# Two small experts last, summed in PSUM onto a residual begun there

## The edit

The two last tiles are now the ranks 11 and 15, of 64 rows each; rank 5 (104 rows) moves up to twelfth place, ahead of rank 4 (108 rows). Neither of the two is stored: both stay in `yo`, and two 0/1 matrices (`picks`) choose their rows. For chunks 0 to 2 the sum is begun in PSUM between the products of the last tile: residual times identity, plus the rows of the tile before. The gathered rows of chunks 0, 1 and 3 are added pairwise on VectorE and go through TensorE once; the final norm of chunks 0 to 2 reads PSUM. The gathers wait for the stores that are left and for the last product of the second tile from the end. The mean square and its epsilon move from VectorE into ScalarE's activations, in the second norm as in the final one, some by halves of 512 columns. The last output is stored in halves.

```diff
-VISIT = [0, 1, 12, 2, 6, 7, 13, 3, 8, 9, 14, 4, 10, 11, 15, 5]
+VISIT = [0, 1, 12, 2, 6, 7, 13, 3, 8, 9, 14, 5, 4, 10, 11, 15]
+KEPT = 2
...
-FIRST = 3
+BEGUN = 3
+PAIRED = [0, 1, 3]
...
-    ylast = ra[:, 3072:4096]
+    sumbank = [(0, 1), (2, 3), (6, 7), (4, 5), (0, 1)]
+    yover = [ra[:, 3072:4096], rb[:, 12288:13312]]
+    picks = [rb[:, 13568:13568 + NTOK], picked]
...
-        return 0 if n == NE - 1 else {P: 1, 96: 6, 64: 2}[held(cap(n))]
+        return 0 if n >= NE - KEPT else {P: 1, 96: 6, 64: 2}[held(cap(n))]
...
-            if b == 0:
-                store(b, NE - 2)
...
+            if i == TT - 1:
+                act.wait_ge(S["ssq2_ready"], i)
+                mean_root_halves(i, junk2, (x[:, i, 0:512], x[:, i, 512:D]), lambda: emptied(act, "wo", i, 0), lambda: emptied(act, "wo", i, 1),
+                                 S["ssq2_ready"], S["sqrt2_ready"])
+                return
             emptied(act, "wo", i, 1)
             if i >= 1:
                 act.wait_ge(S["ssq2_ready"], i)
-            sc.activation(junk2, x[:, i, :], ACT.Square, accum_out=ss[:, 0, i:i + 1]).then_inc(S["ssq2_ready"], 1)
-            act.wait_ge(S["ms2_ready"], i + 1)
-            sc.activation(ss[:, 1, i:i + 1], ss[:, 0, i:i + 1], ACT.Sqrt).then_inc(S["sqrt2_ready"], 1)
+            mean_root(i, junk2, x[:, i, :], S["ssq2_ready"], S["sqrt2_ready"])
+
+        def mean_root(i, to, rows, summed, rooted):
+
+            sc.activation(to, rows, ACT.Square, scale=D ** -0.5, accum_out=ss[:, 0, i:i + 1]).then_inc(summed, 1)
+            act.wait_ge(summed, i + 1)
+            sc.activation(ss[:, 1, i:i + 1], ss[:, 0, i:i + 1], ACT.Sqrt, bias=K("eps")).then_inc(rooted, 1)
+
+        def mean_root_halves(i, to, rows, half_done, parts, summed, rooted):
+
+            part = st[:, 2, i:i + 1]
+            half_done()
+            link(sc.activation(to[:, 0:512], rows[0], ACT.Square, scale=D ** -0.5, accum_out=part))
+            link(sc.activation(part, part, ACT.Identity, bias=K("eps")))
+            parts()
+            sc.activation(to[:, 512:D], rows[1], ACT.Square, scale=D ** -0.5,
+                          accum_out=ss[:, 0, i:i + 1]).then_inc(summed, 1)
...
+            sc.activation(ss[:, 1, i:i + 1], ss[:, 0, i:i + 1], ACT.Sqrt, bias=part).then_inc(rooted, 1)
...
-            act.wait_ge(S["x2_ready"], 2 * d + 2)
-            sc.activation(fy[:, d, 1, :], x[:, d, :], ACT.Square, accum_out=ss[:, 0, d:d + 1]).then_inc(S["ssq3_ready"], 1)
-            act.wait_ge(S["ms3_ready"], d + 1)
-            sc.activation(ss[:, 1, d:d + 1], ss[:, 0, d:d + 1], ACT.Sqrt).then_inc(S["sqrt3_ready"], 1)
+            halves_in = [bank[q][:, :] for q in sumbank[d]] if d < BEGUN else [x[:, d, 0:512], x[:, d, 512:D]]
+            done, n = (S["sum_ready"], 2 * d) if d < BEGUN else (S["x2_ready"], 2 * (d - BEGUN))
+            mean_root_halves(d, fy[:, d, 1, :], halves_in, lambda: act.wait_ge(done, n + 1),
+                             lambda: act.wait_ge(done, n + 2), S["ssq3_ready"], S["sqrt3_ready"])
...
-            dve.wait_ge(S["ssq2_ready"], i + 1)
-            v.tensor_scalar(ss[:, 0, i:i + 1], ss[:, 0, i:i + 1], 1.0 / D, EPS, ALU.mult, ALU.add).then_inc(S["ms2_ready"], 1)
...
-            mine = ov
-            link(v.tensor_scalar(mine, til, float(VISIT[-1]), None, ALU.is_equal))
             hots = rowhot.rearrange("p (k i) n -> p k i n", k=2)
-            link(v.tensor_tensor(hots, hots, mine.unsqueeze(3).to_broadcast([P, 2, TT, P]), ALU.mult))
-            v.tensor_tensor(hots[:, 0], hots[:, 0], hots[:, 1], ALU.add).then_inc(S["sel_ready"], 1)
+            lo, hi = hots[:, :, :, 0:64], hots[:, :, :, 64:P]
+            for mine, to, place_ in ((tt_, hi, VISIT[-2]), (ov, lo, VISIT[-1])):
+                link(v.tensor_scalar(mine, til, float(place_), None, ALU.is_equal))
+                link(v.tensor_tensor(to, lo, mine.unsqueeze(3).to_broadcast([P, 2, TT, 64]), ALU.mult))
+            link(v.tensor_tensor(lo[:, 0], lo[:, 0], lo[:, 1], ALU.add))
+            link(v.tensor_tensor(hi[:, 1], hi[:, 0], hi[:, 1], ALU.add))
+            v.tensor_copy(hi[:, 0], lo[:, 0])
+            v.tensor_copy(lo[:, 1], hi[:, 1]).then_inc(S["sel_ready"], 1)
...
-            out = ylast if turn(i, b) == NE - 1 else yo[:, b, :]
+            out = yover[b] if turn(i, b) >= NE else yo[:, b, :]
...
-        def mean_square(c):
-            dve.wait_ge(S["ssq3_ready"], c + 1)
-            v.tensor_scalar(ss[:, 0, c:c + 1], ss[:, 0, c:c + 1], 1.0 / D, EPS, ALU.mult, ALU.add).then_inc(S["ms3_ready"], 1)
-
         def inverse(c):
             dve.wait_ge(S["sqrt3_ready"], c + 1)
             v.reciprocal(ss[:, 2, c:c + 1], ss[:, 1, c:c + 1]).then_inc(S["rms3_ready"], 1)
 
         def finished(c):
+
+            inverse(c)
             dve.wait_ge(S["rms3_ready"], c + 1)
-            v.scalar_tensor_tensor(fy[:, c, 1, :], x[:, c, :], ss[:, 2, c:c + 1], bc[:, 2, :],
-                                   ALU.mult, ALU.mult).then_inc(S["out_ready"], 1)
-
-        for c in range(TT):
-            if c < FIRST:
-                dve.wait_ge(fy_in[c], 32)
-                for k in range(2):
-                    link(v.tensor_tensor(x[:, c, :], x[:, c, :], fy[:, c, k, :], ALU.add))
-            if c >= 1:
-                mean_square(c - 1)
+            for hf in range(2):
+                cols = slice(512 * hf, 512 * hf + 512)
+                rows = bank[sumbank[c][hf]][:, :] if c < BEGUN else x[:, c, cols]
+                ins = v.scalar_tensor_tensor(fy[:, c, 1, cols], rows, ss[:, 2, c:c + 1], bc[:, 2, cols], ALU.mult, ALU.mult)
+                if c == TT - 1 or hf:
+                    ins.then_inc(S["out_ready"], 1)
+
+        def paired(c):
+            dve.wait_ge(fy_in[c], 32)
+            v.tensor_tensor(fy[:, c, 0, :], fy[:, c, 0, :], fy[:, c, 1, :], ALU.add).then_inc(S["pair_ready"], 1)
+
+        def added(c):
             for hf in range(2):
                 dve.wait_ge(S["sum_ready"], 2 * c + hf + 1)
                 cols = slice(512 * hf, 512 * hf + 512)
-                v.tensor_tensor(x[:, c, cols], x[:, c, cols], bank[(2, 6, 0)[c % 3] + hf][:, :],
-                                ALU.add).then_inc(S["x2_ready"], 1)
-            if c >= 1:
-                inverse(c - 1)
-                finished(c - 1)
-        mean_square(TT - 1)
-        inverse(TT - 1)
-        finished(TT - 1)
+                v.tensor_tensor(x[:, c, cols], x[:, c, cols], bank[sumbank[c][hf]][:, :], ALU.add).then_inc(S["x2_ready"], 1)
+
+        paired(0)
+        paired(1)
+        finished(0)
+        paired(3)
+        finished(1)
+        finished(2)
+        added(3)
+        dve.wait_ge(fy_in[4], 32)
+        for k in range(2):
+            link(v.tensor_tensor(x[:, 4, :], x[:, 4, :], fy[:, 4, k, :], ALU.add))
+        finished(3)
+        added(4)
+        finished(4)
...
         pool.wait_ge(S["moe_stored"], 1)
+        pool.wait_ge(S["y_full"], 2 * (NE - 1))
...
+        def chosen(c, hf, b, start, stop):
+
+            half = slice(64 * hf, 64 * hf + 64)
+            return mm(bank[sumbank[c][hf]][:, :], picks[b][half, c * P:(c + 1) * P], yo[half, b, 0:512],
+                      start=start, stop=stop)
+
+        def begin_sum(c):
+
+            pe.wait_ge(S["y_left"], NE - 1)
+            pe.wait_ge(S["y_right"], NE - 1)
+            for hf in range(2):
+                mm(bank[sumbank[c][hf]][:, :], ident, x[:, c, 512 * hf:512 * hf + 512], start=True, stop=False)
+            for hf in range(2):
+                chosen(c, hf, 0, False, False)
...
                 gate_up_small(bank[2], w, rows)
+                if turn(i, b) == NE - 1:
+                    begin_sum(0)
                 gate_up_small(bank[3], weights(i, b, 1), rows)
...
+            if turn(i, b) in (1, 2):
+                at_q = TT * (turn(i, b) - 1)
+                pe.wait_ge(S["sel_ready"], 1)
+                pe.wait_ge(S["y_left"], turn(i, b))
+                pe.wait_ge(S["y_right"], turn(i, b))
+                for q in range(4):
+                    nc.tensor.transpose(bank[4][:, q * P:(q + 1) * P], rowhot[:, at_q + q, :], ident)
+                ins = nc.tensor.transpose(bank[5][:, 0:P], rowhot[:, at_q + 4, :], ident)
+                if turn(i, b) == 2:
+                    ins.then_inc(S["sel_full"], 1)
...
+            if turn(i, b) == NE - 1:
+                begin_sum(1)
+                pe.wait_ge(S["hidT_evac_a"], smalls(NE - 1))
+                pe.wait_ge(S["hidT_evac_d"], smalls(NE - 1))
+                begin_sum(2)
+                wd = weights(i, b, 2)
...
-            if c >= FIRST:
+            if c in PAIRED:
+                pe.wait_ge(S["pair_ready"], PAIRED.index(c) + 1)
+            elif c < BEGUN:
                 pe.wait_ge(fy_in[c], 32)
-            if c >= 2:
-                pe.wait_ge(S["x2_ready"], max(2, 2 * c - 4))
+            if c == 0 or c == BEGUN:
+                pe.wait_ge(S["y_left"], NE)
+                pe.wait_ge(S["y_right"], NE)
```

(108 more changed lines are left out.)

## The computation

```python
def rms_norm(x, g):
    xf = x.astype(jnp.float32)
    y = xf * lax.rsqrt(jnp.mean(xf * xf, axis=-1, keepdims=True) + EPS)
    return (y * g.astype(jnp.float32)).astype(x.dtype)
...
    hid = jax.nn.silu(jnp.einsum('td,edf->tef', t, w_gate)) * jnp.einsum('td,edf->tef', t, w_up)
    y = jnp.einsum('tef,efd->td', hid * gate[:, :, None].astype(hid.dtype), w_down)
...
        h2 = rms_norm(xs, norm2_g[l]) * (1.0 + sc2) + sh2
        xs = xs + g2 * grouped_moe(h2, w_router, b_router, moe_w_gate[l], moe_w_up[l], moe_w_down[l])
    y_prompt = rms_norm(xp, final_g)
    y_sample = rms_norm(xs, final_g)
```

## The kernel as it stood

| what | value |
| --- | --- |
| median of 3 runs | 693.13 us |
| profiled execution, its own time | 692.17 us |
| span of the profile | 690.3 us |
| TensorE busy | 648.1 us (94%) |
| VectorE busy | 260.8 us (38%) |
| ScalarE busy | 136.7 us (20%) |
| GpSimd busy | 157.3 us (23%) |
| HBM traffic | 267 GB/s over the span |
| DMA rate, 600 to 655 us, by slices | 385 422 298 GB/s |
| last matmul of the last tile ends | 661.96 us |
| out store of the last chunk issued | 687.33 us |

### One profiled run, no edit

How to read it: one execution, slowest core, us unless ns; L and a number is a source line. 1 busy time by engine, 2 the same in 40 slices (tenths; PEclk the granted TensorE clock), 3 DMA queues, 4 the chain that set the end, 5 groups by cost and what they waited for, 6 DMA issues and landing times.

```text
span 690.3 us, 13770 instructions
## 1 busy us (share of the span) xinstructions
PE 648.1 (94%) x5890; PEld 436.9 (63%) x5890; DVE 260.8 (38%) x546; ACT 136.7 (20%) x313; POOL 157.3 (23%) x183
## 2 busy tenths in 40 slices
PE   3899999999999999999989999999999989998875
PEld 2657546556446776544579795967687758755832
DVE  5310099910035884232368612022112111212176
ACT  6112200111146774211131010000010001001112
POOL 6127940810024541041104301000000000000050
PEclk9999999999999999999999999999999999999997
DMA  9996860606967303094196998979999999999783
GB/s 324 387 310 115 251 244 1 244 0 271 314 229 306 123 2 124 0 347 171 45 380 241 347 370 300 389 279 371 392 395 353 398 382 377 399 385 422 298 312 147
DMA packets 50736, 185.47 MB, mean 269 GB/s; under 512 B 7504, under 2 KB 9961, under 8 KB 46320
## 3 DMA queue, kind: packets, MB, share of 16 engines
q1 hardware_dynamic: 43408, 163.18, 63.6%
q0 software_dynamic: 7152, 21.32, 9.9%
q10 hardware_dynamic: 112, 0.04, 0.0%
HBM read 162.28 MB, written 22.31 MB: 267 GB/s over the span
## 4 chain that ended last, share of the span: by engine, by line
PE 85%; DMA 9%; issue 2%; DVE 1%; ACT 1%; POOL 1%; SPq 1%; POOLq 0%; ACTq 0%; DVEq 0%
PE bank L1955 17%; PE bank L1653 12%; PE bank L1778 10%; PE bank L1973 5%; PE bank L1717 5%; PE bank L1982 4%; PE bank L1658 4%; PE bank L1963 4%; PE bank L1596 4%; DMA slots<-in_moe_w_up 4%; PE bank L1614 3%; DMA slots<-in_w_ada 3%; PE bank L1812 2%; PE bank L1672 2%; PE bank L1936 2%
## 5 line engine op out<-in xcount | busy, mean ns | idle before, releaser
L1955 PE MATMUL bank<-rc,rb 128*64 128x108 f32 (+6 forms) x1536 | 89.5, 256 | 6.6 <-issue 4.7
L1955 PEld LDWEIGHTS bank<-rc,rb 128*64 128x64 f32 (+1 forms) x1536 | 87.9, 146 | 7.0 <-issue 4.5
L1653 PE MATMUL bank<-ra,slots 128*128 128x512 f32 x192 | 83.3, 594 | 0.0
L1778 PE MATMUL bank<-slots,rc 128*128 128x512 f32 x160 | 69.9, 593 | 0.0
L1653 PEld LDWEIGHTS bank<-ra,slots 128*128 128x128 f32 x192 | 36.2, 190 | 45.2 <-issue 44.3
L956 DVE SCALAR_TENSOR_TENSOR re<-re,cwT 128x670 f32<-128x670 f32 x60 | 52.3, 944 | 0.0
L610 ACT ACTIVATE rb<-bank 128x512 f32<-128x512 f32 (+1 forms) x64 | 30.3, 524 | 109.5 <-PE bank L1653 49.7
L1778 PEld LDWEIGHTS bank<-slots,rc 128*128 128x128 f32 x160 | 29.9, 190 | 34.9 <-issue 34.9
L1528 POOL COPY gi<-ridx 128x1 uint32<-128x1 uint32 x14 | 3.5, 250 | 202.4 <-PE bank L1936 189.9
L1409 POOL TENSOR_TENSOR mod<-mod,vecT 128x8 f32<-128x8 f32 (+1 forms) x8 | 19.6, 2452 | 125.2 <-ACT mod L610 125.1
L1281 DVE TENSOR_TENSOR re<-re,bank 128x256 f32<-128x256 f32 (+7 forms) x22 | 8.0, 368 | 99.8 <-PE bank L1955 99.8
(11 more groups left out here) (317 smaller groups left out, 864.2 us busy)
## 6 DMA issues: line engine op xcount, KB each, us to landing
slots<-in_w_ada SPq DMA_DIRECT2D x10, 2048.0 KB, 13.9
slots<-in_moe_w_gate SPq DMA_DIRECT2D x8, 2048.0 KB, 12.6
rb<-in_moe_w_gate SPq DMA_DIRECT2D x8, 2048.0 KB, 14.9
slots<-in_moe_w_up SPq DMA_DIRECT2D x8, 2048.0 KB, 15.7
slots<-in_moe_w_down SPq DMA_DIRECT2D x8, 2048.0 KB, 16.2
rb<-in_moe_w_up SPq DMA_DIRECT2D x8, 2048.0 KB, 14.6
rb<-in_moe_w_down SPq DMA_DIRECT2D x8, 2048.0 KB, 13.8
scratch_yd<-rb SPq DMA_DIRECT2D x1, 7680.0 KB, 21.2
```

Source lines behind the costliest of these rows:

```text
L1653: ins = mm(b[:, :], w[:, k, m * P:(m + 1) * P], hT[:, k, 0:NLAT], start=k == 0, stop=k == KD - 1)
L1778: ins = mm(b[:, :], mT[:, k, i * P:(i + 1) * P], wo[k // 4][:, k % 4, 512 * hf:512 * hf + 512], start=k == 4, stop=k == 3)
L1955: ins = mm(bank[q + h][a * m:a * m + m, f * n:f * n + n], w[:, k, o:o + m], rows[:, k, 0:n], start=k == 0, stop=k == KD - 1)
```

## Expected

From about 600 us the expert weight stream was taken to bound the kernel, TensorE close behind. Gains of 2.5 us in the tail and about 0.7 in the norm gave 693.1 - 3.2 = 689.9 us, range 685.5 to 693.5.

## On the chip

The edit cost 1.7% of the run time.

The changed kernel takes 704.42 us in the median (704.26 to 706.89, 4 runs), against 693.17 before. The ratio is 1.0172 (95% interval 1.0146 to 1.0198): 11.25 us slower, where 3.2 us faster was forecast. In a second session it took 703.11 us, a ratio of 1.0154 (1.0114 to 1.0194). The profiled execution took 706.89 us, 2.5 us over its median, so the profile of the second session (703.00 us, span 701.2) is read beside it.

A forecast was written before the change was run, and what follows sets the result against it.

The forecast's parts named there:

- the waits for weights: TensorE near the last experts: waits of 2.02 and 1.84 us, to be filled because larger tiles come earlier.
- the twelve products: TensorE during the last tile: twelve matmuls of 0.45 us begin three sums; last expert ends between 661 and 664 us.
- the fourth pair of gathers: Tail: lands at 671.06 us as before; VectorE adds it by 672.3 and its remaining work sets the end, 687.8.
- the forecast gain of 2.5 us: Tail behind the last expert: VectorE's shorter sequence and the last store end at 687.8 instead of 690.3 us.
- the strongest counter-case: Last store lands earlier, gathers slow the last two weight loads, TensorE ends near 668; with 23 us of tail, 694 us.
- the same time: Start of the gathers: the last store they wait for was to land at about the same time as before, 654.4 us.
- The shorter norm ahead of the experts: Norm before the experts: taking the mean square off VectorE (0.15 us each and a handover) gives about 0.7 us.

## Review

### Why the prediction was wrong

**The begun sums cost more on TensorE's path than was put down for them, and this is the main cause of the 11.25 us.** The begun sums are twelve products between those of the last tile, which start the sums of three chunks of rows. The prediction saw that the larger tiles come earlier and that the waits for weights are filled by them; that step was right (the waits of 2.02 and 1.84 us are gone). It then added the twelve products at 0.45 us each, 5.4 us, and had the last expert end at 661 to 664 us. This term failed: the products take 8.7 us, 1.9 us for the two that carry the residual of a chunk (1.7 in one case) and 1.06 for the two that pick rows, three times over. The price of 0.45 came from dividing 7.13 us by 16 records, but a float32 product of 512 columns leaves two records, so that 7.13 us are eight products of 0.89. Nothing was left to hide them in, as TensorE waited for no weight around them. The last expert ended at 672.2 us in the profile of the change and at 668.9 in that of its repeat, instead of 661.96. With these products left out (and with them the residual and one tile's rows in three of five sums) the last tile took 12.4 us on TensorE instead of 20.6, the last expert ended at 659.1, and the kernel took 696.92 us instead of 704.42 and 703.11: they cost 6.2 to 7.5 us, two thirds of the loss.

**The tail was counted for the wrong engine.** The prediction let the fourth pair of gathers, at 671.06 us, and VectorE behind it set the end, 687.8 us. In both profiles of the changed kernel the gathers are not in the chain of waits. TensorE carries the five sums one after another, from 672.8 to 689.0 in the profile of the repeat, and then VectorE and ScalarE have the two chunks that are added back to the residual, some 9 us, before the last store. The tail behind the last expert's product is 32.3 to 32.9 us, where 28.3 were before and about 24 to 27 were forecast. In the repeat it is a pause of 3.9, sums of 16.2, then 9.1, and 3.1 for the store and the end. With the begun sums left out, the first sum began as soon as the first gathered pair was added (664.6), and the end came 28.7 us behind that. At the full clock it was 26.7 us (697.0 less 670.3, with the jump left out). So, as an estimate from these rows, a first sum at 664.6 would end at about 691.3, where the profile before ended at 690.3: in this form the new tail holds none of the forecast gain of 2.5 us.

**A jump that the prediction did not look for stands at the head of the tail.** TensorE jumps over the code for overflow tiles between the last expert and the sums. With the first two gathered pairs added ahead of the last tile's rows, it still began 3.5 us after all that it needed was there; with the jump left out as well, after 0.15 us. In the change itself the gap behind the first pair is 3.0 us in the first profile and 2.3 in the repeat. The kernel before has the same jump: it took 3.7 us there, from 655.5 to 659.2, under products that ran until 661.96, and cost nothing. In the repeat of the change it took 6.0 us, from 666.6 on, and only 2.3 us of products were left to cover it. The half clock that follows the pause costs 1.6 us more (3.52 less 1.91). The Trainium skill, in "Runtime: NRT & Kernel Launch", section "Instruction fetch mechanics", states that a taken branch to a page outside the window that is held forces a fetch before execution goes on. The traces agree, with 3.7 us for the branch before, 6.0 in the repeat, and two packets of 16 KB on the instruction queue from 668.4 to 672.8 us of the repeat. How much of the branch's time the fetch is, and why it is longer in the change, no run here shows.

**What was right.** The gathers did not get in the way of the weights: the strongest counter-case, gathers that share the queues with the last two loads, did not come, since the stores still queue behind the loads and the first gather starts at 657.4 to 658.6 us, after the weights. They start 2 to 3.3 us later than before, though, where the same time was forecast. The shorter norm ahead of the experts gave less than the 0.7 us of the forecast: from the issue of the first expert's second weight load to the router's products 4.06 us passed before and 3.59 after, 0.47 less. That two large tiles now stand side by side is not the main cause: with the two moved apart the time was 702.21 us, and a gain of up to 2 us is neither shown nor excluded.

**What stays open.** About a third of the loss lies behind the last product. Its parts are read from the trace (the row of five sums on TensorE, the jump, the lower clock), but no run measured what each is worth in the time: with the jump left out the median was 701.01 us against 702.30, with overlapping intervals. With the end rebuilt nearly as in the kernel before and the two small tiles kept, the last expert ended 1.6 us earlier than before the change and the kernel still took 699.65 us, about 6 over the kernel before. There the two picking products of a half followed one another on the same rows of the array, 1.93 us where the single pick before took 0.86; over two chunks that is some 4.3 us, an estimate, and the rest is not taken apart.

### What to carry to other kernels

Before work is moved "into the waits" of an engine, look whether the same change leaves those waits: here the reordering filled 3.9 us of them, and the products meant for them took 8.7. Price a product from a row whose number of products is counted in the code, not from its number of records. And look how much queued work covers a jump: the same jump cost nothing under 6.5 us of products that were still to run (655.5 to 661.96), and delayed the sums by 2.3 us in the repeat of the change, where 2.3 us of products were left.

### What the runs showed of the hardware

The branch over the overflow block took 3.7 us in the kernel before and 6.0 us in the repeat of the change, and TensorE's queued products ran on during it. A pause of 3.9 us on TensorE before the chunk sums was followed by a granted clock of 0.50 (1.2 of 2.4 GHz) in the stretch from 674 to 676 us, a pause of 2.60 us in the kernel before by 0.54 from 672 to 674, and a pause of 0.68 us in the run without the jump by none. Two products on 64 rows each, one on the upper and one on the lower half of the array, took 1.06 us together, where two on 128 rows with as many columns took 1.91. The Trainium skill, in "TensorEngine Tiling (Array Packing)", section "Theoretical Speedup", gives up to 2x for a small dimension of at most 64; the rows agree with 1.8. Where two such products followed one another on the same half, they took 1.93 us. The picking of kept rows is thus the cheap part of a begun sum, and the residual times identity the dear one.
